# A two-layer hybrid decoder step: handovers in chunk order, a shorter last layer, and two heads' norms and one gate in other places

**Profiler page.** One profiled execution on the slowest core, in us unless ns is written; L12 is line 12 of the kernel. 1 busy time (PEld: TensorE's weight loads), 2 busy tenths in 40 slices (PEclk: granted clock), 3 DMA queues, 4 the chain that ended last, 5 costly groups with the idle time before them and its releaser, 6 DMA issues.

```text
span 1996.8 us, 36949 instructions
## 1 busy us (share of the span) xinstructions
PE 1970.1 (99%) x15320; PEld 1882.8 (94%) x15320; DVE 1315.9 (66%) x2165; ACT 793.0 (40%) x1235; POOL 154.2 (8%) x116
## 2 busy tenths in 40 slices
PE   7999999999999999999999999999999999999998
PEld 7999999999999999999999999999999999999998
DVE  5978689745557664466658777886464666644667
ACT  5533423645433432233235244246454333322332
POOL 0000000211112000000300000002120110000003
PEclk9999999999999999999999999999999999999999
DMA  6332123223322222222432312231223222223223
GB/s 254 97 108 85 64 96 107 88 75 106 128 85 94 97 79 95 100 85 82 146 126 96 109 65 85 96 107 67 94 97 139 85 85 104 75 95 106 84 83 129
DMA packets 38288, 199.45 MB, mean 100 GB/s; under 512 B 9298, under 2 KB 10450, under 8 KB 19664
## 3 DMA queue, kind: packets, MB, share of 16 engines
q1 hardware_dynamic: 29376, 180.03, 25.6%
q10 hardware_dynamic: 8784, 17.57, 2.5%
HBM read 187.42 MB, written 12.29 MB: 100 GB/s over the span
## 4 chain that ended last, share of the span: by engine, by line
PE 94%; DVE 4%; ACT 2%; issue 1%; DMA 0%; DVEq 0%
PE acc L632 46%; PE acc L652 14%; PE acc L655 7%; PE acc L654 7%; PE acc L658 7%; PE acc L647 7%; PE m L750 1%; ACT tmp L1039 1%; PE m L737 1%; PE m L673 1%; PE m L693 0%; PE acc L931 0%; PE m L836 0%; PE m L824 0%; PE m L758 0%
## 5 line engine op out<-in xcount | busy, mean ns | idle before, releaser
L632 PE MATMUL acc<-xs,whi 128*128 128x256 f32 (+1 forms) x4480 | 722.9, 284 | 0.0
L632 PEld LDWEIGHTS acc<-xs,whi 128*128 128x128 f32 x4480 | 618.1, 189 | 0.0
L632 PE MATMUL acc<-xs,wlo 128*128 128x256 f32 x2240 | 459.9, 287 | 12.7 <-DVE xs L1377 10.0
L1060 ACT ACTIVATE whi<-raw 128x1024 fp32r<-128x1024 f32 (+2 forms) x340 | 329.8, 998 | 233.3 <-PE acc L658 105.5
L1396 DVE TENSOR_TENSOR wlo<-raw,whi 128x1024 fp32r<-128x1024 f32 (+2 forms) x340 | 402.4, 1192 | 22.6 <-ACT whi L1060 22.3
L632 PEld LDWEIGHTS acc<-xs,wlo 128*128 128x128 f32 x2240 | 349.8, 189 | 24.6 <-DVE wlo L1361 10.0
L652 PE MATMUL acc<-xs,whi 128*128 128x512 f32 x704 | 277.1, 394 | 0.0
L1039 ACT ACTIVATE gt<-gt 128x520 f32<-128x520 f32 x226 | 144.3, 638 | 189.1 <-DVE gt L1387 184.2
L655 PE MATMUL acc<-xs,whi 128*128 128x264 f32 x704 | 200.2, 284 | 0.0
L654 PE MATMUL acc<-xs,whi 128*128 128x264 f32 x704 | 200.1, 284 | 0.0
L658 PE MATMUL acc<-xs,wlo 128*128 128x264 f32 x704 | 199.4, 283 | 0.0
(11 more groups left out here) (249 smaller groups left out, 2963.1 us busy)
## 6 DMA issues: line engine op xcount, KB each, us to landing
raw<-in_wt SPq DMA_DIRECT2D x142, 1024.0 KB, 4.7
raw<-in_wt SPq DMA_DIRECT2D x16, 768.0 KB, 4.1
raw<-in_wt SPq DMA_DIRECT2D x16, 640.0 KB, 3.9
x<-yt ACTq DMA_DIRECT2D x2, 2080.0 KB, 9.2
yt<-x ACTq DMA_DIRECT2D x16, 260.0 KB, 2.1
x<-in_xt SPq DMA_DIRECT2D x4, 520.0 KB, 6.9
yt<-in_xt SPq DMA_DIRECT2D x1, 2080.0 KB, 17.2
s<-in_gs ACTq DMA_DIRECT2D x4, 512.0 KB, 3.6
```

Source lines behind the costliest of these rows:

```text
L632: ins = nc.tensor.matmul(out[:, part], a, of_part, start=first and n == 0, stop=last and n == 2)
L1060: nc.scalar.activation(whi[:, ts, 0:length], raw[:, e, off:off + length], ACT.Copy)\
```

**Timings so far.**

- time, median of 3: 1997.75 us (1997.37 to 1998.72)
- profiled execution: 1998.61 us, span 1996.8 us
- granted TensorE clock, mean: 0.998
- TensorE busy: 1970.1 us, 99%
- VectorE busy: 1315.9 us, 66%
- ScalarE busy: 793.0 us, 40%
- GpSimd busy: 154.2 us, 8%
- chain that ended last: PE 94%, DVE 4%, ACT 2%, issue 1%
- storing one chunk of the result, 260 KB: 2.1 us from issue to landing (median of 16)

**Computes.**

```python
def trunk_layer(x, ...):                     # DEPTH = 2, D_MODEL = 1024, D_FF = 2816, float32
    xn = rms_norm(x, norm_mix)
    proj = xn @ w_in                         # inputs of four branches, and 4 x 1024 gates
    o_a = sc_b * causal_dwconv(sc_c * sc_h)                          # width 3
    o_b = silu(layer_norm(causal_dwconv(cf_a * sigmoid(cf_b))))      # width 31
    o_c = sliding_window_attention(rope(rms_norm(q)), rope(rms_norm(k)), v)
    o_d = rms_norm(gla_recurrence(gq, gk, gv, log_a)) * silu(gg)     # 4 heads of 128
    branch_d = einsum('blrc,rcd->blrd', [o_a, o_b, o_c, o_d], w_branch)
    x = x + einsum('blrd,blrd->bld', sigmoid(gates), branch_d) @ w_out
    h_gate, h_up = split(rms_norm(x, norm_ffn) @ w_ffn_in)
    return x + (silu(h_gate) * h_up) @ w_ffn_out, ...                # and the new states
```

**Patch.**

`w_out`'s chunks and, in the second layer, the first two slots are computed one after the other; the sum for rstd (`side(0)`) comes three steps before the second slot's end instead of two. The last layer no longer loads a next layer's weights or makes a next layer's parts and squares of x, and its last chunk is accumulated, added and stored in two parts (256 and 264 tokens). Branch D's last two heads are normalised beside the slots 36 and 37 after S_GA, no longer 32 and 33. VectorE takes slot S_GA + 7 out of PSUM before the weight rests and small steps of that slot.

```diff
-G_N = S_GA + 30
-LO_FIRST = (*range(S_GA + 5, S_GA + 8), *range(G_N, G_N + 6))
+G_N = [S_GA + n for n in (30, 31, 36, 37)]
+def head_at(n):
+    return G_N.index(n) if n in G_N else -1
+LO_FIRST = (*range(S_GA + 5, S_GA + 8), *(n + d for n in G_N for d in range(3)))
+EVAC_FIRST = (S_GA + 7,)
...
# SyncE, TensorE
+                    final = layer == DEPTH - 1
...
-                    for e in range(2):
-                        unit(UNITS + e, e, 2048)
+                    if not final:
+                        for e in range(2):
+                            unit(UNITS + e, e, 2048)
...
-                        h = n - G_N
+                        h = head_at(n)
...
-                    for n in range(2):
-                        if layer:
-                            pe.wait_ge(s["acc_out"], at("acc_out", layer) + n - 1)
-                        tile_ready(n)
-                    for k in range(KD):
+                    steps = [(k, n) for k in range(KD) for n in range(2)]
+                    if layer:
+                        steps = [(k, n) for n in range(2) for k in range(KD)]
+                    for i, (k, n) in enumerate(steps):
+                        if i == len(steps) - 3:
+                            side(0)
+                        if k == 0:
+                            if layer:
+                                pe.wait_ge(s["acc_out"], at("acc_out", layer) + n - 1)
+                            tile_ready(n)
+                        pe.wait_ge(s["xlo_done"], at("xlo_done", layer) - KD + k + 1)
+                        w = slice(k * P, k * P + P)
+                        ins = product(acc_of(slot_of(n)), whi[:, n, w], wlo[:, n, w], *x_parts(k),
+                                      k == 0, k == KD - 1)
                         if k == KD - 1:
-                            side(0)
-                        pe.wait_ge(s["xlo_done"], at("xlo_done", layer) - KD + k + 1)
-                        for n in range(2):
-                            ...
+                            ins.then_inc(s["acc_done"], 1)
...
-                    for e in range(2):
-                        pe.wait_ge(s["acc_out"], at("acc_out", layer) + N_O + e - 1)
-                        tile_ready(T_O + e)
-                    for ks in (range(KD - 1), range(KD - 1, KD)):
-                        ...
-                    for e in range(2, 4):
-                        whole(N_O + e, T_O + e, e, of_m, None, T_O, N_O + e)
+                    for e in range(4):
+                        whole(N_O + e, T_O + e, e, of_m, None if e else "m_split", T_O, N_O + e)
...
+                        def in_two(n, t, e):
+                            pe.wait_ge(s["acc_out"], at("acc_out", layer) + n - 1)
+                            tile_ready(t + 1)
+                            out, tail = acc_of(slot_of(n)), slice(TA, T)
+                            for first_tokens in (True, False):
+                                for k in range(count):
+                                    ...     # first the two matmuls of the first 256 tokens for all k, then the three of the rest
+                                ins.then_inc(s["acc_head" if first_tokens else "acc_done"], 1)
...
+                        if final:
+                            chunk(n0 + KD - 2, t0 + 2 * KD - 4, 0, False)
+                            in_two(n0 + KD - 1, t0 + 2 * KD - 2, 1)
...
# ScalarE: the squares of head h beside slot n now come ahead of rstd of the head of slot n - 1
+                            else:
+                                a.wait_ge(s["y_head"], 1)
+                                a.dma_start(yt[:, j, 0:TA], x[:, j, 0:TA]).then_inc(y_out, 16)
                             a.wait_ge(s["acc_out"], at("acc_out", layer) + n0 + j + 1)
-                            a.dma_start(yt[:, j], x[:, j]).then_inc(y_out, 16)
-                            act(xhi[:, j], x[:, j], name="xhi_done", scale=gmix[:, j:j + 1])
+                            if final:
+                                part = slice(TA if j == KD - 1 else 0, T)
+                                a.dma_start(yt[:, j, part], x[:, j, part]).then_inc(y_out, 16)
+                            else:
+                                ...
# VectorE
+                        if n in EVAC_FIRST:
+                            evac(n, kind, c)
                         if n not in LO_FIRST:
                             side(n)
                         while lo_next[0] <= last_tile(n + 2):
...
-                        evac(n, kind, c)
+                        if n not in EVAC_FIRST:
+                            evac(n, kind, c)
...
+                        if layer == DEPTH - 1:
+                            for j in range(KD - 1):
+                                chunk(j // 2, j % 2, length, length)
+                            n, xj = n0 + KD - 1, x[:, KD - 1]
+                            dve.wait_ge(s["acc_head"], 1)
+                            nc.vector.tensor_tensor(xj[:, 0:TA], xj[:, 0:TA], acc_of(slot_of(n))[:, 0:TA], ALU.add)\
+                                .then_inc(s["acc_fold"], 1)
+                            dve.wait_ge(s["acc_fold"], at("acc_fold", layer) + n + (1 - N_O))
+                            nc.vector.tensor_tensor(xj[:, 0:TA], xj[:, 0:TA], rest_of(slot_of(n)), ALU.add)\
+                                .then_inc(s["y_head"], 1)
+                            dve.wait_ge(s["acc_done"], at("acc_done", layer) + n + 1)
+                            nc.vector.tensor_tensor(xj[:, TA:T], xj[:, TA:T], acc_of(slot_of(n))[:, TA:T], ALU.add)\
+                                .then_inc(s["acc_out"], 1)
+                            return
...
# GpSimd
+                    if layer == DEPTH - 1:
+                        break
```

More of the change, by code:

```diff
@@ L389, in build @@
             "acc_out": "... and taken out of PSUM (VectorE)",
+            "acc_head": "the last chunk's first tokens are accumulated (TensorE)",
+            "y_head": "... and added to x",
             "par_in": "the layer's parameters",
@@ L612, in _ @@
                     load(kts[:, :, 0:WIN - 1], kc, "kts_in")
-                    sp.wait_ge(s["xlo_done"], at("xlo_done", layer))
-                    sp.dma_start(gmix[:], gm[layer + 1]).then_inc(s["gm_in"], 16)
+                    final = layer == DEPTH - 1
+                    if not final:
+                        sp.wait_ge(s["xlo_done"], at("xlo_done", layer))
+                        sp.dma_start(gmix[:], gm[layer + 1]).then_inc(s["gm_in"], 16)
                     unit(3, 1, 2048)
@@ L619, in _ @@
                     units(T_F2B // 2, UNITS, FB * P)
-                    for e in range(2):
-                        unit(UNITS + e, e, 2048)
-                    sp.wait_ge(raw_in[1], raw_at(layer) + 16 * (UNITS // 2))
+                    if not final:
+                        for e in range(2):
+                            unit(UNITS + e, e, 2048)
+                        sp.wait_ge(raw_in[1], raw_at(layer) + 16 * (UNITS // 2))
             @block.tensor
@@ L893, in side @@
                             sum_over_channels(2 * (h % 2), [tmp[:, 2]], "gn_mm")
-                    done = 0
                     order = {0: 0, 2: 1, 1: 2, 3: 3}
-                    for n in range(2):
-                        if layer:
-                            pe.wait_ge(s["acc_out"], at("acc_out", layer) + n - 1)
-                        tile_ready(n)
-                    for k in range(KD):
-                        if k == KD - 1:
-                            side(0)
-                        pe.wait_ge(s["xlo_done"], at("xlo_done", layer) - KD + k + 1)
-                        for n in range(2):
[L906 to L910, removed]
+                    steps = [(k, n) for k in range(KD) for n in range(2)]
[12 more added lines that the diff above has]
+                                      k == 0, k == KD - 1)
+                        if k == KD - 1:
+                            ins.then_inc(s["acc_done"], 1)
                     side(1)
@@ L990, in ffn_in, with ffn_out @@
                                 whole(i * 4 + (n0 + e), i * 4 + (t0 + e), e, of_x, None, t0, n0 + e)
-                    def ffn_out(n0, t0, count, before):
+                    def ffn_out(n0, t0, count, before, final=False):
                         half = count // 2
+                        def in_two(n, t, e):
[4 more added lines that the diff above has]
+                                for k in range(count):
+                                    ts = (2 * e + k // half + t0) % 4
+                                    w = slice((k % half) * P, (k % half) * P + P)
+                                    first, last = k == 0, k == count - 1
+                                    if first_tokens:
+                                        if not first:
+                                            nc.tensor.matmul(out[:, 0:TA], wlo[:, ts, w], hhi[:, k, 0:TA],
+                                                             start=False, stop=False, skip_group_check=True)
```

(57 more changed lines are left out.)

**Outcome.** New time over old: 0.9928, so faster.

| | before | after |
|---|---|---|
| time, median | 1998.24 us (4 runs, 1997.37 to 1998.83) | 1983.51 us (4 runs, 1983.32 to 1984.50) |
| ratio | | 0.9928, 95% interval 0.9916 to 0.9941 |
| profiled execution: time, span | 1998.61 us, 1996.8 us | 1983.32 us, 1981.5 us |
| TensorE busy | 1970.1 us, 99% | 1967.3 us, 99% |
| VectorE busy | 1315.9 us | 1293.3 us |

TensorE reads 99% busy on both sides; the Trainium skill (Trainium Kernel Development and Optimization, Performance Expectations) calls matmul busy time a bad measure of the distance to the limit, because matmuls are pipelined.

What follows compares the result with a forecast made beforehand. TensorE was taken to bound the kernel, with only its gaps to win. Terms 1.6 + 1.2 + 1.2 + 3.0 + 0.9 + 3.1 = 11.0 us gave 1986.8 us, between 1984.5 and 1991.0.

Steps and rivals of the forecast that it cites:

- The forecast's premise: TensorE, busy 99% of the span and with 94% of the chain its own work, leaves only its gaps to win.
- the two waits before the norms' sums: Branch D's last two heads: moving their norms removes the 0.8 us per layer before the norm's sums, 1.6 us.
- the four of the output projection (`w_out`): Output projection: chunk order removes the 1.9 us at its start and 1.1 us before its third chunk, 3.0 us.
- the gate: Slot S_GA + 7, taken out first: 1.2 of 2.0 us won, since what crowded VectorE puts off may be waited for.
- The layer boundary: Between the layers: chunk order wins 0.9 us of a 1.4 us wait, as VectorE's rests run slowly there.
- the sum for rstd: Second slot of each layer: a sum one step earlier nearly removes about 0.65 us of waiting per layer, 1.2 us.
- The way to be slower: Three handovers in chunk order each wait some 5 us for rests, ending near 2002 us; chance of slower 0.02.
- The end: After the last product: without rests nobody reads, 6.3 us until the span's end become about 3.2 us, 3.1 less.

**Why the prediction was right in kind and too small.**

**The main cause.** The kernel became 14.7 us faster because TensorE no longer waits at the five places of the list of waits: that won about 10.7 us, and the shorter end 3.35 us. With one part put back at a time, the stretch it belongs to grew by 3.9 us for `w_out` in chunk order, 3.35 us for the end, 2.4 us for the order of the first slots with the earlier sum, 2.2 us for the moved norms and 1.7 us for the gate taken out first: 13.6 us together. Another 0.5 us is the first layer's earlier sum: its third slot starts 3.18 us after that sum with 18 products in between, before 2.98 us with 12, and six products are 0.72 us. 1.5 us more is TensorE's clock, and the start of the profiled run after was 0.4 us slower; with these it makes, within 0.1 us, the 15.3 us by which the spans differ.

**What bounds the kernel.** The forecast's premise, that only TensorE's gaps can be won, was right but for the clock: all listed gaps but the first and two small ones vanished, no new ones appeared on the list, and TensorE's share of the chain rose from 94% to 98%. The clock's 1.5 us came out of TensorE's own work.

**The step that failed: each wait was priced at its listed idle time.** The forecast counted 7.9 us for the waits, their idle time by the list less some discounts, and they were worth 10.7 us. The list counts idle time from the end that the profile shows for the last product, 0.28 us after its start, but in a full pipeline the next one starts 0.12 us after it, and after a wait the first products also start further apart. At the layer boundary before (timeline: start us, us, engine, line, operation, count, [idle before <- releaser]):

```profile
1000.30 0.28 PE L658 MATMUL acc<-hs,wlo 128*128 128x264 f32 x1
...
1001.98 0.48 PE L632 MATMUL acc<-xs,wlo 128*128 128x256 f32 x2 [1.40 <-DVE x L1803]
...
1002.30 0.64 PE L632 MATMUL acc<-xs,whi 128*128 128x256 f32 x4
```

and after:

```profile
994.70 0.28 PE L672 MATMUL acc<-hs,wlo 128*128 128x264 f32 x1
994.82 0.40 PE L646 MATMUL acc<-xs,wlo 128*128 128x256 f32 x2
...
995.06 0.65 PE L646 MATMUL acc<-xs,whi 128*128 128x256 f32 x4
```

Start to start it was 1.68 + 0.32 us and is 0.12 + 0.24 us: 1.64 us for a listed 1.40. So it went at the other places: the two waits before the norms' sums, listed and forecast at 1.6 us, were worth 2.2 us; the four of the output projection (`w_out`), 3.0 us listed and forecast, 3.9 us. At the gate 2.0 us were listed and 1.2 us forecast, since what VectorE puts off there might be waited for next. That reason held: the waits themselves cost 2.6 us, later short delays took 0.9 us back, and 1.7 us was won.

**The layer boundary and the sum for rstd.** At the boundary 0.9 us was forecast, 0.5 us less than the wait, out of fear that the last x tile would come late in chunk order. Boundary and rstd sum of the second layer together gave 2.35 us where about 1.5 us had been counted, and the first layer's earlier sum gave 0.5 us where 0.6 us had been: there the third slot still starts 0.78 us after the start of the four products ahead of it, where 0.48 us is usual, a delay that the list does not show. Afterwards VectorE's last rest of x starts at 999.14 us, 4.4 us after the last product of the layer before, and takes 0.48 us, and the step that needs it starts at 999.85 us: it just fits. The way to be slower, that each handover in chunk order would wait some 5 us for its rests, did not come about: no wait is listed at any of them.

**The end.** With the old end, VectorE went on writing rests that nobody reads after the last product, 6.6 us from that product's start to the end of the span; with the new one it is 3.2 us. 3.1 us was forecast and 3.35 us measured; the argument held as it stood.

**What was missing: TensorE's clock.** Where nothing was changed, between the first query norm and the slot ga, the first layer took 238.26 us before and 236.72 us after, and the forecast had no term for that. The granted clock of that stretch explains it (start:end us, its length, busy us of PE, PEld, DVE, ACT and POOL, granted clock, DMA share, GB/s); before, in the first and the second layer:

```profile
145.00:158.00 13.00, 13.00 (x102) 12.79 (x101) 7.48 (x16) 3.76 (x11) 0.00 (x0) 0.89 0.23 81
1134.00:1149.00 15.00, 15.00 (x116) 14.71 (x116) 9.23 (x20) 3.75 (x11) 0.00 (x0) 0.89 0.21 72
```

and after, at the same places of the two layers:

```profile
145.00:158.00 13.00, 13.00 (x112) 12.71 (x112) 9.00 (x18) 3.65 (x11) 0.00 (x0) 1.00 0.23 81
1126.00:1141.00 15.00, 15.00 (x121) 14.49 (x120) 9.29 (x20) 3.77 (x11) 0.00 (x0) 0.92 0.20 72
```

A mean granted clock of 0.89 is a short time at the lower level, 1.2 GHz, within a stretch at 2.4 GHz: pairs of products start 0.43 us apart in the low part and 0.24 us apart outside it. The Trainium skill (TensorE: Matmul & The Clock Gate, Part 1) names an idle level of 1.2 GHz and a busy one of 2.4 GHz; the trace agrees. Each low stretch costs about 1.5 us. The kernel before had it in both layers in both of its profiles, the kernel after in the second layer alone.

Why is settled only in part. In the first layer it went with the start of the launch. Five profiles have the changed kernel's code up to that place (the changed kernel, and four kernels with one later part put back): the two in which the first 78 products took 10.9 and 11.2 us have the low stretch there, and the three in which they took 11.6, 12.1 and 12.1 us have not. Three profiles start in the order of the kernel before, with 84 products up to the same sum: where these took 12.1 and 12.4 us (the kernel before, twice) the low stretch is there, and where they took 12.7 us (the changed kernel with only the order of the first slots and the place of the sum put back) it is not. So a part of the 1.5 us is the luck of the launch. Whether the change also made low stretches rarer is open: all 30 further runs of the kernel before show a mean granted clock of 0.998 or 0.997, and four runs of the changed kernel with the same long end 0.998, 0.998, 0.999 and 1.0, so the launch alone does not seem to explain it.

**What the miss was made of.** Of the 4.3 us between the forecast and the spans' difference, 2.8 us are the waits (the refilling of the pipeline above all, and the boundary's discount), 0.3 us the end and 1.5 us the clock, less 0.4 us for the slower start. The medians differ by 14.7 us, 3.7 us more than the forecast. Without the clock's 1.5 us the median after would have been about 1985.0 us (an estimate: 1983.51 us and 1.54 us), and inside the range: the waits were undervalued, and the clock, in part by luck, carried the time out of the range.

**What to carry to other kernels.**

Price a wait of a pipelined engine from the start of the last instruction before it to the start of the second after it, against the same two where nothing waits; here the waits cost 0.2 to 0.3 us each more than their listed idle time. What is won can still be less, where a delay too short for the list stays or comes in its place. Where two chunks need the same late tile, chunk order was the better one here, since a chunk's own length covers the tile's delay: computing two side by side makes both results come out together and moves the wait behind them (1.1 us listed before the third chunk of `w_out`, none in chunk order). And compare landmarks, not only medians: they give each part of a change its own time, and show what happened where nothing was changed.

**What was not expected of the hardware.**

TensorE's clock falls for a moment in the middle of a kernel in which that engine reads 99% busy. Ahead of it in the kernel before stand a wait of 0.32 us and 16 products of only 8 columns each that take 1.95 us, and eight of 128 columns; then pairs of products start 0.43 us apart for about 3 us, until they are back at 0.24 us. It costs about 1.5 us each time. The start varies too: the first 78 products took between 10.9 and 12.1 us in five profiles that have the same code there, so launches can differ by over 1 us before their first slot is done. In these profiles the launches with the fast start are those that meet the low stretch later in the first layer.
